# Where a strided view is taken, and how far the convolution trails: a decoder trunk on eight cores

## The edit

Eight places change.

- A GLU row in SBUF is laid out as it lies in DRAM: four segments, one for each residue, each with 8 zeros ahead. The product writes runs of 106 elements and reads the gate and the PSUM bank with a stride of four; before, it read in sequence and wrote with a stride of a segment. Its lead of zeros is set by VectorE in each row and travels with it, so the store of zeros at the start goes away.
- The statistics are kept by residue. `za` works by residue on both operands and on its result, and `zb2` reads that result with a stride and writes in order of time.
- `conv` of row c runs with GLU row c + 3, before with c + 2; the rest of the chain (`stack`, `yout`, `yin`, `fold`) moves with it.
- `convs` moves to the third tile of a GLU row.
- `oldstate` (a load of constants and a copy from DRAM to DRAM) moves from the second piece behind the first stacks to GLU row 4.
- Eight `cu` tiles lie between the end of the GLU rows and `lns`, before six; one follows `lne`, before one; one instead of three is left among the first rows of `za`.
- `lnl` works on a residue as soon as its variance is there, not on a tile after all.
- The sums of squares (`ones`) alternate between two banks, so `out` and the first two GLU rows have six banks in turn, before seven.

```diff
     def conv(l, c, h):
         w.append(("conv", l, c, 2 * h))
         w.append(("conv", l, c, 2 * h + 1))
-        if h == 1:
-            w.append(("convs", l, c))
...
-        w += [("sgl", l), ("oldstate", l)]
+        w.append(("sgl", l))
         for c in range(2, NCH):
             for ti in TI:
                 w.append(("glu", l, c, ti))
-                if ti == 0 and c >= 3:
-                    w.append(("fold", l, c - 3))
-                if ti == 1:
-                    conv(l, c - 2, 0)
-                    w.append(("stack", l, c - 1, 0))
+                if ti == 0 and c >= 4:
+                    w.append(("fold", l, c - 4))
+                if ti == 1 and c >= 3:
+                    conv(l, c - 3, 0)
+                    w.append(("stack", l, c - 2, 0))
+                if ti == 2:
+                    w.append(("convs", l, c - 2))
                 if ti == 4:
                     w.append(("aout", l, c))
-                    conv(l, c - 2, 1)
-                    w.append(("stack", l, c - 1, 1))
-                    w.append(("yout", l, c - 2))
                     if c >= 3:
-                        w.append(("yin", l, c - 3))
+                        conv(l, c - 3, 1)
+                        w.append(("stack", l, c - 2, 1))
+                        w.append(("yout", l, c - 3))
+                    if c >= 4:
+                        w.append(("yin", l, c - 4))
             if c == 3:
                 w.append(("sgm", l))
             if c == 4:
-                w.append(("sgt", l))
-        w.append(("cu", l, 0, 0))
-        w.append(("fold", l, 5))
+                w += [("sgt", l), ("oldstate", l)]
+        w += [("cu", l, 0, 0), ("fold", l, 4)]
+        conv(l, 5, 0)
+        w += [("stack", l, 6, 0), ("convs", l, 6), ("cu", l, 0, 1)]
+        conv(l, 5, 1)
+        w += [("stack", l, 6, 1), ("yout", l, 5), ("yin", l, 4), ("cu", l, 0, 2), ("fold", l, 5), ("convs", l, 7)]
+        w += [("ro", l, "ap"), ("ro", l, "as")]
         conv(l, 6, 0)
-        w.append(("stack", l, 7, 0))
-        w.append(("cu", l, 0, 1))
+        w += [("stack", l, 7, 0), ("cu", l, 0, 3)]
         conv(l, 6, 1)
-        w.append(("stack", l, 7, 1))
-        w += [("yout", l, 6), ("yin", l, 5)]
-        w.append(("cu", l, 0, 2))
-        w.append(("fold", l, 6))
-        w += [("ro", l, "ap"), ("ro", l, "as")]
+        w += [("stack", l, 7, 1), ("yout", l, 6), ("yin", l, 5), ("cu", l, 0, 4), ("fold", l, 6)]
         conv(l, 7, 0)
-        w.append(("cu", l, 0, 3))
+        w.append(("cu", l, 1, 0))
         conv(l, 7, 1)
-        w += [("yin", l, 6), ("yout", l, 7)]
-        w += [("cu", l, 0, 4), ("fold", l, 7), ("cu", l, 1, 0), ("yin", l, 7)]
+        w += [("yin", l, 6), ("yout", l, 7), ("cu", l, 1, 1), ("fold", l, 7), ("cu", l, 1, 2), ("yin", l, 7)]
         w += [("lns", l, r) for r in range(NRES + 1)]
-        w += [("lnl", l, ti) for ti in TI]
-        w += [("lne", l, ti) for ti in TI]
-        w.append(("cu", l, 1, 1))
+        w += [("lnl", l, r) for r in range(NRES + 1)]
+        w += [("lne", l, r) for r in range(NRES + 1)]
+        w.append(("cu", l, 1, 3))
         pend = None
         for c in range(NCH):
             for ti in TI:
...
                 if pend:
                     w.append(pend)
                 pend = ("zb2", l, c, ti)
-            if c < 3:
+            if c == 0:
                 w.append(pend)
                 pend = None
-                w.append(("cu", l, 1, 2 + c))
+                w.append(("cu", l, 1, 4))
         w.append(pend)
...
-    STB = 7
+    STB = 6
...
+    def stat_part(k, r):
+        return stats[:, k, r * NIDX:r * NIDX + NIDX] if r < NRES else stats[:, k, SEQ:T]
+
     def by_residue(row, t0, n):
-        return row[:, 0:SEQ].rearrange("p (r t) -> p t r", r=NRES)[:, t0 // NRES:(t0 + n) // NRES, :]
-
-    def stat_part(k, r):
-        if r == NRES:
-            return stats[:, k, SEQ:T]
-        return stats[:, k, 0:SEQ].rearrange("p (t r) -> p r t", r=NRES)[:, r, :]
-
-    def in_groups(ap):
-        return ap.rearrange("p (t r) -> p t r", r=NRES)
+        return row[:, 0:SEQ].rearrange("p (r t) -> p r t", r=NRES)[:, :, t0 // NRES:(t0 + n) // NRES]
+
+    def segments(buf):
+        return buf[:, AB0:AB0 + NRES * SEG].rearrange("p (r x) -> p r x", r=NRES)
+
+    def regrouped(ap):
+        return ap.rearrange("p (t r) -> p r t", r=NRES)
...
             if k == "glu":
                 _, l, c, ti = s
                 n = SZ[ti]
+                if c == 2 and ti == 0:
+                    ring[0] = STB + 1
...
-                    bank(s[:3], (A["xrs"], (lx, ti, 0)), STB)
+                    bank(s[:3], (A["xrs"], (lx, ti, 0)), STB + ti % 2)
...
             elif k == "lnl":
-                _, l, ti = s
-                st = stats[:, 1, OFF[ti]:OFF[ti] + SZ[ti]]
-                a.wait_ge(Dv["var"], ("lns", l, NRES))
-                act(out=st, in_=st, func=AF.Ln, bias=epsc[:, 1:2], scale=1.0).then_inc(A["rstd"].sem, A["rstd"].tick((l, ti, 0)))
+                _, l, r = s
+                a.wait_ge(Dv["var"], ("lns", l, r))
+                act(out=stat_part(1, r), in_=stat_part(1, r), func=AF.Ln, bias=epsc[:, 1:2], scale=1.0).then_inc(A["rstd"].sem, A["rstd"].tick((l, r, 0)))
             elif k == "lne":
-                _, l, ti = s
-                st = stats[:, 1, OFF[ti]:OFF[ti] + SZ[ti]]
-                a.wait_ge(A["rstd"], (l, ti, 0))
-                act(out=st, in_=st, func=AF.Exp, scale=-0.5).then_inc(A["rstd"].sem, A["rstd"].tick((l, ti, 1)))
+                _, l, r = s
+                a.wait_ge(A["rstd"], (l, r, 0))
+                act(out=stat_part(1, r), in_=stat_part(1, r), func=AF.Exp, scale=-0.5).then_inc(A["rstd"].sem, A["rstd"].tick((l, r, 1)))
...
-                          op0=ALU.add, op1=ALU.mult)
+                if ti == 0:
+                    v.e.memset(segments(buf)[:, :, 0:SPAD], 0.0)
+                ins = stt(out=segments(buf)[:, :, SPAD + off // NRES:SPAD + (off + n) // NRES], in0=regrouped(g[:, 0:n]), scalar=1.0,
+                          in1=regrouped(bv[:, 0:n]), op0=ALU.add, op1=ALU.mult)
...
-                ins = tt(out=in_groups(t1[:, 0:m]), in0=by_residue(row, off, m), in1=in_groups(stats[:, 0, off:off + m]), op=ALU.subtract)
+                by_r = t1[:, 0:m].rearrange("p (r t) -> p r t", r=NRES)
+                ins = tt(out=by_r, in0=by_residue(row, off, m), in1=by_residue(stats[:, 0, :], off, m), op=ALU.subtract)
                 if ti == 4:
                     v.wait_ge(A["conv_out"], (l, c, 4))
                     ins = tt(out=t1[:, m:n], in0=row[:, SEQ:T], in1=stats[:, 0, SEQ:T], op=ALU.subtract)
                 ins.then_inc(Dv["za_in"].sem, Dv["za_in"].tick((l, c, ti)))
-                v.wait_ge(A["rstd"], (l, ti, 1))
+                v.wait_ge(A["rstd"], (l, NRES, 1))
                 v.wait_ge(Dv["za_in"], (l, c, ti))
-                tt(out=t1[:, 0:n], in0=t1[:, 0:n], in1=stats[:, 1, off:off + n], op=ALU.mult).then_inc(
-                    Dv["za_t"].sem, Dv["za_t"].tick((l, c, ti)))
+                ins = tt(out=by_r, in0=by_r, in1=by_residue(stats[:, 1, :], off, m), op=ALU.mult)
+                if ti == 4:
+                    ins = tt(out=t1[:, m:n], in0=t1[:, m:n], in1=stats[:, 1, SEQ:T], op=ALU.mult)
+                ins.then_inc(Dv["za_t"].sem, Dv["za_t"].tick((l, c, ti)))
             elif k == "zb2":
                 _, l, c, ti = s
                 n = SZ[ti]
                 v.wait_ge(A["zsilu"], ("za", l, c, ti))
                 v.wait_ge(A["tsilu"], (l, c, ti))
-                tt(out=tile_(S23, c, ti), in0=tmpD[("za", l, c, ti)][:, 0:n], in1=tmpA[("za", l, c, ti)][:, 0:n], op=ALU.mult).then_inc(
-                    Dv["za_out"].sem, Dv["za_out"].tick((l, c, ti)))
+                dst, t1, sz, m = tile_(S23, c, ti), tmpD[("za", l, c, ti)], tmpA[("za", l, c, ti)], PR[ti]
+                ins = tt(out=dst[:, 0:m].rearrange("p (t r) -> p t r", r=NRES), in0=t1[:, 0:m].rearrange("p (r t) -> p t r", r=NRES),
+                         in1=sz[:, 0:m].rearrange("p (t r) -> p t r", r=NRES), op=ALU.mult)
+                if ti == 4:
+                    ins = tt(out=dst[:, m:n], in0=t1[:, m:n], in1=sz[:, m:n], op=ALU.mult)
+                ins.then_inc(Dv["za_out"].sem, Dv["za_out"].tick((l, c, ti)))
...
-                if c == 0 and l == 0:
-                    sp.wait_ge(lead_ok, 0)
-                dma(out=asc_d.ap()[c, :, :, :, SPAD:SEG].rearrange("c r g x -> g c r x"),
-                    in_=ab[abn(l, "a", c)][:, AB0:AB0 + SEQ].rearrange("p (r x) -> p r x", r=NRES)).then_inc(
+                dma(out=asc_d.ap()[c].rearrange("c r g x -> g c r x"), in_=segments(ab[abn(l, "a", c)])).then_inc(
                     a_out[c % 2].sem, a_out[c % 2].tick((l, c), 16))
```

More of the change, by code:

```diff
@@ L495, in build @@
     y_in = [sig("y_in%d" % i) for i in range(2)]
-    lead_ok = sig("lead_ok")
     pick_ok = sig("pick_ok")
@@ L606, in group @@
             wend[i] = key
-        ring[0] = 7
+        ring[0] = STB
```

(19 more changed lines are left out.)

## The computation

```python
D_MODEL = 1024; SEQ = 2048; DEPTH = 4; CONV_A_WIDTH = 31
def mixer_layer(x, ...):
    xn = rms_norm(x, norm_g)
    h = einsum('bld,de->ble', xn, w_in)          # 13 blocks of 1024 columns
    # branch A
    a = a_val * sigmoid(a_gate)                  # GLU
    a_conv = causal_dwconv(a, past, w_conv_a)    # 31 taps, each channel by itself
    a_out = silu(layer_norm(a_conv + b_conv_a)) * silu(z_a)
    p_a = a_out @ w_proj_a
    # branch B: gMLP over chunks of 128; branch C: gated convolution of 3 taps
    m = g0 * p_a + g1 * p_b + g2 * p_c           # g = sigmoid(gates + b_gate)
    return x + m @ w_out
```

## The kernel as it stood

| | |
|---|---|
| time, median of 3 runs | 4522.01 us |
| profiled execution, its own time | 4533.94 us |
| its span, slowest core (others from 4498.0) | 4532.1 us |
| TensorE matmul busy | 4227.4 us (93%) |
| VectorE busy | 2632.2 us (58%) |
| ScalarE busy | 1416.3 us (31%) |
| mean granted TensorE clock, slowest core | 0.969 |
| TensorE idle for the squares' tiles (L735 <- L934), of it before 100 us | 58.2 us, 56.3 us |
| second layer from its first stack to its `cu` tiles, 1222 to 1440 us: TensorE busy, VectorE busy | 179.13 us, 170.32 us |
| `zb2`, L1084, VectorE: number, mean | 160, 593 ns |

### Its profile

How to read it: one execution, slowest core, us unless ns; L and a number is a source line. 1 busy time by engine, 2 the same in 40 slices (tenths; PEclk the granted TensorE clock), 3 DMA queues, 4 the chain that set the end, 5 groups by cost and what they waited for, 6 DMA issues and landing times.

```text
span 4532.1 us, 68796 instructions; the slowest of 8 cores (4498.0 to 4532.1 us)
## 1 busy us (share of the span) xinstructions
PE 4227.4 (93%) x24096; PEld 2191.7 (48%) x24096; DVE 2632.2 (58%) x4425; ACT 1416.3 (31%) x2499; POOL 168.9 (4%) x207
## 2 busy tenths in 40 slices
PE   4789999999888999999988899999997899999998
PEld 1344555445444555544543445554554445555454
DVE  3787364454588536445468854645556983554545
ACT  3244112512334311242233431124223352123323
POOL 0000000000000000000000000000000000000000
PEclk7899999999999899999999999999998999999999
DMA  8752332323883233232487333222267722322224
GB/s 131 166 135 38 38 38 44 48 48 49 199 187 75 38 38 38 44 61 38 69 198 168 78 48 33 45 45 43 38 142 162 187 44 29 38 44 38 48 38 146
DMA packets 304016, 354.70 MB, mean 78 GB/s; under 512 B 19776, under 2 KB 289216, under 8 KB 296768
## 3 DMA queue, kind: packets, MB, share of 16 engines
q0 software_dynamic: 192960, 149.04, 25.2%
q1 hardware_dynamic: 110720, 201.27, 16.1%
HBM read 427.92 MB, written 80.28 MB: 112 GB/s over the span
## 4 chain that ended last, share of the span: by engine, by line
PE 76%; DVE 11%; DMA 4%; issue 4%; ACT 3%; SPq 1%; DVEq 0%; ACTq 0%
PE bank L604 69%; PE bank L702 5%; DMA mbuf<-asc 3%; DVE tmpD L1070 2%; DVE accS L1052 2%; DVE ab L1006 1%; DVE tmpD L1050 1%; DVE S L1084 1%; DMA stg<-x 1%; PE bank L627 1%; DVE mbuf L1211 1%; PE bank L735 1%; PE bank L760 1%; DMA asc<-ab 1%; DVE xn L1161 0%
## 5 line engine op out<-in xcount | busy, mean ns | idle before, releaser
L604 PE MATMUL bank<-xn,wring 128*128 128x424 bf16 (+2 forms) x15360 | 2915.3, 347 | 85.4 <-ACT tmpA L894 23.5
L604 PEld LDWEIGHTS bank<-xn,wring 128*128 128x128 bf16 x15360 | 1474.4, 99 | 1446.5 <-issue 208.3
L604 PE MATMUL bank<-S,wring 128*128 128x424 bf16 (+1 forms) x3520 | 711.2, 345 | 12.8 <-ACT tmpD L887 12.0
L903 ACT ACTIVATE tmpA<-bank,colh 128x424 f32<-128x424 f32 (+1 forms) x480 | 292.6, 614 | 997.4 <-PE bank L604 942.1
L604 PEld LDWEIGHTS bank<-S,wring 128*128 128x128 bf16 x3520 | 346.4, 98 | 303.5 <-issue 16.4
L1102 DVE SCALAR_TENSOR_TENSOR tmpA<-tmpA,bank 128x424 f32<-128x424 f32 (+1 forms) x320 | 190.3, 595 | 487.6 <-PE bank L604 484.6
L1006 DVE SCALAR_TENSOR_TENSOR ab<-tmpA,bank 128x424 bf16<-128x424 f32 (+1 forms) x160 | 308.0, 2071 | 108.1 <-ACT tmpA L819 77.5
L1098 DVE SCALAR_TENSOR_TENSOR mbuf<-tmpA,bank 128x424 bf16<-128x424 f32 (+1 forms) x160 | 94.9, 595 | 337.6 <-PE bank L604 337.2
L1320 POOL DMA_DIRECT2D wring<-w_in x152 | 133.3, 882 | 3700.5 <-PE bank L604 3430.0
L604 PE MATMUL bank<-mbuf,wring 128*128 128x424 bf16 (+1 forms) x1280 | 255.6, 345 | 0.0
L702 PE MATMUL bank<-wring,xn 128*128 128x512 bf16 (+1 forms) x1088 | 244.7, 379 | 0.0
(11 more groups left out here) (116 smaller groups left out, 2979.2 us busy)
## 6 DMA issues: line engine op xcount, KB each, us to landing
wring<-w_in POOLq DMA_DIRECT2D x56, 1024.0 KB, 11.6
wring<-w_in POOLq DMA_DIRECT2D x96, 512.0 KB, 13.7
mbuf<-asc SPq DMA_DIRECT2D x128, 260.0 KB, 10.0
asc<-ab SPq DMA_DIRECT2D x32, 512.0 KB, 10.8
ysc<-mbuf SPq DMA_DIRECT2D x32, 512.0 KB, 10.0
xsc<-S SPq DMA_DIRECT2D x72, 212.0 KB, 8.9
S<-xsc SPq DMA_DIRECT2D x72, 212.0 KB, 9.5
S<-ysc SPq DMA_DIRECT2D x28, 512.0 KB, 9.5
```

Of the source, the lines that this page charges most:

```text
L604: ins = mm(b[:, 0:n], lhsT=W[:, k, col0:col0 + 128], rhs=rhs[k], start=(k == 0), stop=(k == NCH - 1))
L903: act(out=g[:, 0:n], in_=banks[s][:, 0:n], func=AF.Tanh, bias=colh[:, l % 2, j, br:br + 1], scale=0.5).then_inc(A["gate"].sem, A["gate"].t ...
```

## Expected

TensorE, busy 4227 of 4532 us, was taken to bound the kernel. The terms -66 - 12 - 9 - 15 - 15 - 15 + 22 = -110 us gave 4412 us, 8 times in 10 between 4370 and 4475.

## Timing with the edit

New time over old: 0.974, so faster.

The changed kernel takes 4404.58 us against 4521.47 us: the ratio is 0.974 (95% interval 0.9718 to 0.9762), a gain of about 117 us; the time is 7 us below the 4412 us forecast. By that measure the kernel before has 4515.9 us and the changed kernel 4396.3 us on its first chip, 4397.6 us on another.

What follows compares the result with a forecast made beforehand.

Steps and rivals of the forecast that it cites:

- off the path: GLU product: falling from 2071 to say 700 ns frees 219 us of VectorE, most of it not shortening the kernel.
- 9 on the product's waits: TensorE's waits for the GLU product (L1006): the shorter product takes them away, -9 us.
- 15 on the `cu` tiles: Start of `cu` tiles (L894): VectorE no longer lags there, so two thirds of TensorE's waits go, -15 us.
- 15 around the statistics: Around `lns`: an estimated -15 us from VectorE's relief by the shorter GLU product.
- the convolution's row more: Convolution 0: one more GLU row (14.3 us) ahead cuts waits for stacks from 76.2 to about 10 us, -66.
- The clock, 12 us: TensorE's clock, low behind the stalls for stacks: gives back an estimated 3 us a layer, -12 us.
- the 60 us at the start that the change leaves: Kernel start: some 60 us of TensorE's idle time and slow stretches, expected to stay.
- New waits in `za`, +20 us: `za`: VectorE needs 870 + 599 + 593 ns a tile against TensorE's 1432, one `cu` tile left; +5 a layer, +20.
- The second bank for squares, -15 us: Sums of squares: a second bank takes most of the 22.0 us of waits on L941, -15 us.
- +2 for the bank that other work lost: `out`: having six banks costs +2 us.
- The rival, strided reads as dear as scattered writes: Stride-of-four reads cost as much as scattered writes did; time ends 240 us higher, 4652 us; slower was given 0.05.
- Its second half: Rival's claim that `zb2` slows as well, so VectorE falls behind in `za` some 1.5 us on each of 160 tiles.

## Afterwards

### Why the total was right and its terms were not

The prediction gave 4412 us, and the kernel takes 4404.58 us. The total is right, but by terms that missed in opposite directions, so that it comes within 7 us is luck.

**The main cause of the gain is VectorE's shorter GLU product.** With only the scattered write put back, the product went from 925 to 2011 ns and the kernel took 54 us longer (4451.4 against about 4397 us). The stretch from the first convolution to the statistics went from 164.23 back to 175.59 us in layer 2, with VectorE busy 147.66 of it; over the four layers this stretch has 47 of the 54 us. The prediction called most of this relief "off the path" and allowed 39 us for it (9 on the product's waits, 15 on the `cu` tiles, 15 around the statistics). It counted the waits that bore VectorE's name, 11.9 us on the product. With the scattered write alone put back, the waits on the product rose by only 5 us, and those on ScalarE's gate of the GLU by 31 us (37.3 against 6.7), because ScalarE waits in order for the sample convolution on VectorE and lets the next gate go late. The term was too small although it counted on more: the product fell to 925 ns, not 700.

**The step that failed most is the convolution's row more.** A whole GLU row between a row's store and its convolution was to give 66 us of waits for stacks and 12 us of clock, less 20 us of new waits in `za`: 58 us. With the old order of work put back alone the kernel took 26.5 us longer. The waits did not fall to 10 us but from 76.2 to 34.8: the first convolution of a layer waits no more, but in each layer that of row 3 waits 7.7 to 10.1 us, for a stack load issued just behind a copy of 2176 KB from DRAM to DRAM. That load took 24.5 us in layer 2, where the median is 8.9. Before, the copy was issued earlier, and the load behind it took 24.8 us; no run moves the copy alone, so its part is likely and not shown. The order also gives some back. Counted at 0.18 us a matmul, with five GLU tiles (14.4 us) and two `cu` tiles (11.5 us) moved between the stages, layer 2 of the changed kernel has the first convolution 10.7 us earlier than with the old order (351.6 against 347.9 + 14.4, from the last spatial product of the layer before), then loses 0.7 us up to the statistics (164.2 against 166.4 + 11.5 - 14.4) and 2.0 us in `za` and after (496.6 against 506.1 - 11.5): 8.0 us in this layer.

**The clock, 12 us, was near in size and at the wrong step.** On core 3 of each execution the 24096 matmuls were busy 4201.1 us before and 4180.3 in the changed kernel, at a mean granted clock of 0.977 and 0.985. With the old order alone put back they were busy 4181.8 us, with the scattered write alone 4197.2. So what the clock gave back came with the write, and hardly with the stalls that the order takes away, as far as one core of each execution tells.

**The start was said to be left as it is; it gave 24 us.** The removed store of zeros was not priced at all. With it alone put back the kernel took 24 us longer (29 by the lowest of all runs): 64 KB in 4096 packets of 16 bytes took 42.7 us, and the loads of x beside it left TensorE idle for 25.8 us. The trace of before had shown this as its longest wait of all, 27.0 us on a square, and the prediction counted it in the 60 us at the start that the change leaves.

**New waits in `za`, +20 us.** The waits on the gate of `za` did rise, from 14.7 to 33.6 us, with 1.43 us of TensorE against 2.03 us of VectorE a tile (579 + 585 + 867 ns). But the stage as a whole did not get longer: from the statistics to branch B layer 2 took 508.9 us before, with two `cu` tiles more, 497.4 without their 11.5, and 496.6 now. The term was right in kind and too large: against the old order, with all else changed, it is 2.0 us in this layer.

**The second bank for squares, -15 us, with +2 for the bank that other work lost.** With one bank put back the kernel took about 9 us longer, which is barely clear of the spread; the 22.0 us of waits on the deviation only changed their name.

**The rival, strided reads as dear as scattered writes,** did not happen: the product took 925 ns, and 2011 with the write scattered again. Its second half is true in a small way, since `zb2` did slow by 274 ns, but `za` gained 291 on the subtraction.

Together, forecast and measured: write and order 97 and 70 us, the store 0 and 24, the bank 13 and 9, anything else 0 and 16; in all 110 and 119 (4515.9 to about 4397). The 16 us no run isolates. Part of them may belong to the statistics by residue and the access patterns of `za` and `zb2`: from the statistics to branch B the kernel with order and write put back took 506.4, 505.7, 506.4 and 505.7 us in the four layers, the kernel before 509.8, 509.0, 508.4 and 508.9 on its core 2, 12 us more in all; that is read from two traces and not shown.

### What to carry to other kernels

Where engines work in order, a wait list names the last releaser: before calling relief of an engine "off the path", compare the length of the stage with that engine's busy time in it (147 of 177 us here), and follow what the named releaser itself waited for. Price every DMA at the start by its packets and not only by its bytes. A stall taken away by consuming later is worth what is left after the next collision, so look at what else will be in the DMA queues at the new place.

### What the runs showed of the hardware

- Writing 424 bf16 one by one to segments 1040 bytes apart took 2042 ns in a VectorE operation on two f32 operands; reading both operands at a stride of 16 bytes and writing runs of 106 took 960 ns; such an operation in sequence 597 ns. Two f32 operands read at a stride of 424 bytes, with the result written in sequence: 894 ns. The Trainium skill, "SBUF — State Buffer", section "Door 1: The DMA port swizzle", says that SBUF is laid out in lines of 16 bytes and an access that goes to a new line each time pays a penalty; the trace agrees for reads (960 and 894 against 597 ns), and shows that this scattered write of 2-byte elements cost far more than the reads at these strides. One of the two operands of the product lies in PSUM, so its 960 ns are not of SBUF alone.
- A store of 64 KB in 4096 packets of 16 bytes took 42.7 us. In the kernel before, which has this store too, the DMA engines moved 102 GB/s meanwhile (46 to 73 us); without it they moved 247 GB/s (46 to 58 us).
- A stack load (260 KB) issued just behind a copy of 2176 KB from DRAM to DRAM took 24.5 to 24.8 us in three kernels that issue the copy at two different places; the median load took 8.2 to 9.4 us.
- After TensorE's 8.5 us of idleness for the stack, the 24 convolution matmuls took 2.75 us instead of 1.49; the window from 2340 to 2353 us, which holds the idleness and those matmuls, has a granted clock of 0.71, between the levels of 1.2 and 2.4 GHz, and the next 10 us 0.87.
